# Half of tile 0's down projection moves from pass 7 into tile 1's last stage, in place of constant products

## Chip, cores and metric

One core of one Trainium2 chip runs the whole kernel. The metric is the device time of one execution in microseconds (us), median of several. Everything is float32.

## What is computed

A two-layer model on 256 tokens of width 1024, followed by one more block (names with `_2`). Each of the first two layers ends in a PEER feed-forward: every token picks 8 x 16 = 128 experts, multiplies its activation with 128 gathered rows of table `u`, and sums 128 gathered rows of table `v`:

```python
ub = jnp.take(u, eb, axis=0)
act = jax.nn.gelu(jnp.einsum('thkd,td->thk', ub, xb), approximate=False)
vb = jnp.take(v, eb, axis=0)
return jnp.einsum('thk,thkd->td', gb * act, vb)
```

Behind each PEER stand a layer norm and a gated embedding (`x + sigmoid(x @ gate) * (p @ proj)`). The third block, whose parts the change moves, is

```python
x = x + jnp.concatenate([y_nsa, y_conv, y_gla], axis=-1) @ w_out[i]
h = rms_norm_2(x, ffn_norm_g[i])
x = x + (jax.nn.silu(h @ ffn_w_gate[i]) * (h @ ffn_w_up[i])) @ ffn_w_down[i]
gate = jax.nn.sigmoid(rms_norm_2(x, ple_norm_g[i]) @ ple_w_gate[i])
x = x + (p[i] @ ple_w_proj[i]) * gate
...
return rms_norm_2(x, final_norm_g)
```

`ffn_w_down` is 2816 x 1024: for one tile of tokens, 22 blocks of 128 rows times two halves of 512 columns.

## The kernel before

The 256 tokens are two tiles of 128 (one per partition). The gathered rows set the frame: there are eight **passes** of 128 rows (layer, tile, table u or v), numbered 0 to 7. Pass 6 and pass 7 are table u and table v of layer 2's tile 1. GpSimd issues one gather (512 KB, 128 rows of 4 KB) for each column of picks into one of 12 row slots of the buffer `ROWS` (`issue_gathers`, line 946). VectorE takes a slot when its gather has landed: in a v pass it adds `gate * row` to `XP`, two PSUM banks (`use_row`, line 995). A slot's next gather waits until its row was used, so some 12 gathers are in flight. VectorE's program has calls `gather_some(k)` between its other steps, which use the next k rows.

Beside the passes the engines work on another tile. While VectorE takes the rows of passes 6 and 7, which belong to tile 1, the other engines do the third block of tile 0 (`tails`): the embedding, `mixers_in` (input projections, convolution, gated linear attention, compression), `nsa_attention`, `mixers_out`, and `ffn`. When pass 7's last row is used, `peer_done(7)` does tile 1's layer norm, and the third block of tile 1 follows with nothing beside it: `embed`, `mixers_in`, `nsa_attention`, `mixers_out`, `ffn`, `finish`. This is tile 1's last stage. Each of these functions is a phase; at its end (`end_phase`) TensorE, ScalarE and VectorE meet.

Weights come through a stream in a fixed order (`enter`, `enter_tail`), issued by SyncE's queue alone (`store_and_load`, line 571). While the passes run, the stream has three 2 MB slots, `ring`; behind the last pass it also has the 48 KB per partition of `ROWS` as three more (slots 3, 4 and 5 are row slots 0-3, 4-7 and 8-11). A load waits until its slot's former content was read, and in order: a load that waits holds up all behind it. The first load into `ROWS` waits for the last row of pass 7.

In `ffn` (line 2580) TensorE makes gate and up in six steps of up to 512 columns, turns the product (`FT`), and multiplies it by the down weights: `ffd{tile}{half}{piece}`, with pieces of 8, 8 and 6 blocks. For tile 0 this is 44 products of 128x512, all inside pass 7; VectorE adds both halves to `X` (`add_to_x`, line 2551), the first after 14 more rows, the second after the last row.

`XP` has no use in tile 1's last stage until tile 0's last gate is made there. In some places where TensorE would wait for VectorE or ScalarE the program has products of the identity with a constant, whose result nobody reads:

```python
def keep_warm(n, cols=512):
    for _ in range(n):
        mul(XP[:, 0:cols], ident, CN[:, 0:cols], True, True)
```

There are 5 in `peer_done(7)`, 3 in `embed` of tile 1, 1 + 2 + 2 + 1 + 3 in its `mixers_in`; 1 in a bank of its own ends `nsa_attention`. A product of two 128-row float32 operands appears in the trace as two MATMUL records.

Tile 0's last steps are also in tile 1's last stage. Its RMS norm (`act_rms`, `act_turn_early`, a root) and the turn of `X` for it are in `peer_done(7)`; the 16 products of its gate are two each in steps 0 to 7 of tile 1's `nsa_attention` (`pe_last_gate`, line 2372). The attention works head by head: scores of head i, then the probabilities of head i-1 turned, then the outputs of head i-2. PSUM has six banks, given out in turn: a job waits until the sixth job before it was taken out.

## Time and profile before

| | |
|---|---|
| median of 3 runs | 2253.85 us (2250.35 to 2257.93) |
| profiled execution, its span | 2259.6 us |
| the profiled execution's own time | not listed apart from its span |
| busy in the span | TensorE 68%, VectorE 64%, GpSimd 44%, ScalarE 14% |
| moved by DMA | 760.62 MB, mean 337 GB/s |
| of it gathered rows (queue q0) | 536.94 MB |
| of it weights and the rest (queue q1) | 222.60 MB |
| mean granted TensorE clock | 0.811 of full speed |

Times in the trace count from the start of the span. Pass 7's rows are used from 1699.86 to 1939.2, and tile 1's last stage runs from there to the end at 2259.6. A row of the timeline gives start, duration, engine, line and the operands; in brackets stands the idle time before it and what ended that. "x16" counts records, so it is 8 products of 128x512. In a row of stretches follow busy time (and instructions) of TensorE, its weight loads, VectorE, ScalarE, GpSimd, then the granted clock (1.00 is 2.4 GHz, 0.50 is 1.2 GHz), the DMA share and GB/s.

### The profile page before, as it was taken

The page shows a single profiled execution, that of the slowest core. Times are in us where ns is not written, and L with a number is a line of the kernel's source. Part 1 is how long each engine was busy: PE and PEld are TensorE (multiplying, and loading weights), DVE is VectorE, ACT ScalarE, POOL GpSimd, SP SyncE. Part 2 cuts the span into 40 slices and gives each one's busy share as a digit, 9 for nine tenths or more (in the row PEclk, how much of TensorE's full clock was granted, in tenths as well). Part 3 has the DMA queues.
Part 4 walks back from the last instruction along what each step waited for, and adds up shares of the span by engine and source line. Part 5 has one row for each costly group of instructions (what it writes and reads, how often), then busy time and mean ns, then how long its engine had stood idle before and what let it go on. Part 6 is the DMA issues. An engine that isn't in the chain of part 4 may idle for free. (4 is left out here: it accounts for less than half of the span.)

```text
span 2259.6 us, 17114 instructions
## 1 busy us (share of the span) xinstructions
PE 1527.2 (68%) x5282; PEld 879.4 (39%) x5282; DVE 1450.5 (64%) x3168; ACT 323.1 (14%) x778; POOL 985.0 (44%) x1058
## 2 busy tenths in 40 slices
PE   8987600467656539776573897666576656899998
PEld 7446600222225225422341552235252232376453
DVE  1236898779587875678688468786978676444101
ACT  1220100011112111111120111111321000123111
POOL 0102466667665555566455456653446444000000
PEclk9989855688867669987766899778767877899999
DMA  7436999999999999999999999999989999973672
GB/s 260 85 117 245 394 408 409 337 360 370 371 379 403 404 406 358 361 365 367 407 399 405 365 342 368 375 401 386 391 293 403 399 398 399 366 243 130 242 260 93
DMA packets 268005, 760.62 MB, mean 337 GB/s; under 512 B 21295, under 2 KB 46590, under 8 KB 267275
## 3 DMA queue, kind: packets, MB, share of 16 engines
q0 software_dynamic: 147456, 536.94, 61.8%
q1 hardware_dynamic: 120458, 222.60, 27.8%
q8 instruction: 43, 0.70, 0.1%
q14 instruction: 48, 0.39, 0.0%
HBM read 756.84 MB, written 2.62 MB: 336 GB/s over the span
## 5 line engine op out<-in xcount | busy, mean ns | idle before, releaser
L946 POOL DMA_INDIRECT ROWS<-in_peer_u,IDX x512 | 483.3, 944 | 455.5 <-DVE ROWS L991 266.9
L946 POOL DMA_INDIRECT ROWS<-in_peer_v,IDX x512 | 487.8, 953 | 357.2 <-PE bank L292 121.4
L991 DVE SCALAR_TENSOR_TENSOR ROWS<-ROWS,XP 128x1024 f32<-128x1024 f32 x512 | 602.3, 1215 | 23.7 <-issue 12.3
L995 DVE SCALAR_TENSOR_TENSOR XP<-ROWS,GATE,XP 128x1024 f32<-128x1024 f32 x316 | 405.8, 1284 | 155.9 <-DMA ROWS<-in_peer_v,IDX 133.7
L292 PE MATMUL bank<-ROWS,DG 128*128 128x512 f32 x774 | 380.0, 649 | 94.2 <-DMA ROWS<-in_peer_v,IDX 78.5
L292 PE MATMUL bank<-ring,XT 128*128 128x512 f32 (+6 forms) x912 | 392.7, 589 | 62.3 <-DMA ring<-in_ffn_w_up 32.0
L292 PEld LDWEIGHTS bank<-ring,XT 128*128 128x128 f32 x912 | 185.6, 214 | 249.9 <-issue 179.4
L292 PEld LDWEIGHTS bank<-ROWS,DG 128*128 128x128 f32 x774 | 157.5, 209 | 309.8 <-issue 201.8
L292 PE MATMUL bank<-XT,ring 128*128 128x128 f32 (+2 forms) x1504 | 209.4, 301 | 57.1 <-issue 27.4
L292 PEld LDWEIGHTS bank<-XT,ring 128*128 128x128 f32 (+1 forms) x1504 | 198.3, 204 | 71.8 <-issue 35.7
L307 PE MATMUL bank<-CN,X 128*128 128x128 f32 x128 | 27.1, 384 | 184.9 <-issue 90.7
L391 POOL TENSOR_TENSOR stat<-stat,CN 128x1 f32<-128x1 f32 x5 | 2.8, 552 | 304.6 <-DVE stat L1870 132.5
L292 PE MATMUL bank<-KEYT,QP 128*128 128x128 f32 x128 | 22.0, 333 | 162.9 <-DVEq L472 159.5
L1031 ACT ACTIVATE DG<-CN,GATE 128x128 f32<-128x128 f32 x192 | 71.0, 397 | 326.0 <-PE bank L292 198.6
L307 PEld LDWEIGHTS bank<-CN,X 128*128 128x128 f32 x128 | 22.5, 202 | 197.8 <-issue 197.8
L292 PE MATMUL bank<-ring,FT 128*128 128x512 f32 x132 | 67.2, 669 | 27.6 <-DMA ring<-in_ffn_w_down 19.9
L292 PEld LDWEIGHTS bank<-KEYT,QP 128*128 128x128 f32 x128 | 20.6, 246 | 164.9 <-issue 160.7
L1171 DVE MAX8 TV<-bank 128x8 f32<-128x128 f32 x64 | 14.3, 284 | 87.8 <-PE bank L292 86.7
L292 PE MATMUL bank<-VEC,CN 13*128 13x512 f32 x76 | 46.3, 756 | 30.6 <-DVEq L472 23.3
L292 PE MATMUL bank<-ROWS,XT 128*128 128x512 f32 (+3 forms) x176 | 65.3, 528 | 1.4 <-ACT XT L1847 1.4
L292 PEld LDWEIGHTS bank<-ring,FT 128*128 128x128 f32 x132 | 28.0, 217 | 65.6 <-issue 52.3
L886 POOL TENSOR_SCALAR_AFFINE_SELECT ROWS<-ROWS 128x128 f32<-128x128 f32 x16 | 4.3, 294 | 112.9 <-ACT ROWS L778 112.9
(408 smaller groups left out, 1461.6 us busy)
## 6 DMA issues: line engine op xcount, KB each, us to landing
ring<-in_peer_w_q SPq DMA_DIRECT2D x16, 2048.0 KB
ring<-in_ple_w_gate SPq DMA_DIRECT2D x9, 2048.0 KB
ring<-in_ffn_w_gate SPq DMA_DIRECT2D x8, 2048.0 KB
ring<-in_ffn_w_up SPq DMA_DIRECT2D x7, 2048.0 KB
ring<-in_a_w_in SPq DMA_DIRECT2D x6, 2048.0 KB
ring<-in_w_in SPq DMA_DIRECT2D x6, 2048.0 KB
ring<-in_ffn_w_down SPq DMA_DIRECT2D x6, 2048.0 KB
ROWS<-in_peer_u,IDX POOLq DMA_INDIRECT x512
```

The costliest lines, as they stand in the source:

```text
L292: return mm(out_, lhsT, rhs, start=start, stop=stop, skip_group_check=True)
L307: last = tr(b[:, j * P:(j + 1) * P], src[:, tt, (g + j) * P:(g + j + 1) * P], ident)
L391: G.tensor_tensor(cells, cells, CN[:, at:at + cells.shape[1]], ALU.pow).then_inc(*tick(name_out))
L886: ins = G.affine_select(block_, block_, [[1, P]], ALU.is_ge, zero, base=0, channel_multiplier=-1)
L946: G.indirect_dma_start(ROWBUF[slot(n, c)][:, :], None, tables[table], bass.IndirectOffsetOnAxis(IDX[:, tt, c:c + 1], axis=0)).then_inc(row ...
L991: V.scalar_tensor_tensor(row, row, 1.0, XP[:, :], ALU.mult, ALU.mult, accum_out=ACTV[:, tt, c:c + 1]).then_inc(row_used, 1)
L995: V.scalar_tensor_tensor(XP[:, :], row, gate, XP[:, :], ALU.mult, ALU.add).then_inc(row_used, 1)
L1031: A.activation(DG[tensor_used(n, x) % DIAGS][:, :], ident, ACT.Copy, scale=GATE[:, tt, c:c + 1]).then_inc(diag_ready, 1)
L1171: V.max(vals[:, k, at:at + 8], source(k)).then_inc(*tick("dve_step"))
```

## The change

1. The second half (columns 512 to 1023) of tile 0's down projection leaves `ffn((0,))`: its three weight pieces (8 + 8 + 6 blocks, 5.77 MB), its 22 products and VectorE's add. `FT` now outlives the phase.
2. The three pieces enter tile 1's part of the stream. The first two go to the slots 4 and 5 ahead of everything else, as soon as rows 119 and 123 of pass 7 are used; the third stands behind the compression weights. `TAIL_SLOTS` gives the slots by hand.
3. `first_down(n)` makes the next n of the 22 products into `XP[:, 0:512]`, where `keep_warm` stood: 6 in `peer_done(7)`, 4 in `embed`, 2 + 3 + 4 + 3 in `mixers_in`. The last 3 constant products of `mixers_in` stay, in a bank. VectorE adds the result to tile 0's `X` in `mixers_in`.
4. Tile 0's norm and turn leave `peer_done(7)` and `embed`. In tile 1's `nsa_attention` TensorE turns `X` in step 0, ScalarE squares it ahead of its first step and copies the turned tile in step 1, and the gate's products are in steps 2 to 9. GpSimd takes the root.
5. Buffers: some constants live in `ROWS` until the gathers start, a few scratch tiles share memory.

```diff
-            slot_no.append(n % RING if not last_gather else (n - last_gather[0] + RING) % (RING + MORE))
+            slot_no.append(n % RING if not last_gather else tail_slot(n - last_gather[0]))
...
+TAIL_SLOTS = (4, 5, 3, 0, 1, 2, 4, 3, 0, 1, 2, 4, 5, 3, 0, 1)
...
         last_gather.append(len(stream))
+        enter_down(0, 1, (0, 1))
         enter_tail(1)
...
+        def first_down(n):
+            for _ in range(n):
+                x, k = down_left.pop(0)
+                k0, k1 = DOWN[x]
+                key = f"ffd01{x}"
+                if k == k0:
+                    PE.wait_ge(*landed(key))
+                last = mul(XP[:, 0:512], later["ff_turned"][:, k, :], slot_of(key)[:, k - k0, :], k == 0, k == DOWN[-1][1] - 1)
+                if k == k1 - 1:
+                    last.then_inc(*tick("down_first"))
+                    released[place[key]] = now("down_first")
...
                     elif n >= RING:
-                        sp.wait_ge(row_used, dve_used(len(passes) - 1))
+                        upto = 1 + max(c for c in range(PICKS) if slot(end, c) * D // SLOT == slot_no[n] - RING)
+                        sp.wait_ge(row_used, dve_used(end, sum(c < upto for c in dve_rows[end])))
...
                 if n == 7:
-                    pe_turn(PE, "xt", X, None, tiles=(0,))
                     pe.wait_ge(S("sums_taken"), n // 2 + 1)
-                    keep_warm(5)
+                    first_down(6)
...
                 if behind_rows:
-                    keep_warm(3)
+                    first_down(4)
...
                 if tt == 1:
-                    keep_warm(2)
+                    first_down(4)
                 pe.wait_ge(*nth("k_decayed", 1))
...
                 V.wait_ge(*now("conv_normed"))
+                if tt == 1:
+                    V.wait_ge(S("down_first"), 3)
+                    V.tensor_tensor(X[:, 0, 512:1024], X[:, 0, 512:1024], XP[:, 0:512], ALU.add).then_inc(*tick("first_x"))
...
+                    if (tt, i) == (1, 0):
+                        pe.wait_ge(S("first_x"), 1)
+                        pe_turn(PE, "xt", X, None, tiles=(0,))
...
             def _(act):
+                if tt == 1:
+                    A.wait_ge(S("first_x"), 1)
+                    act_rms("first_ple", (0,), root=False)
                 for i in range(NH + 1):
+                    if (tt, i) == (1, 1):
+                        act_turn_early("ple", 0)
```

**The weight stream at the end of tile 0.** SyncE's queue before, from tile 0's second down piece to the first loads into `ROWS` (L571 is the stream's load; what a load waits for is in brackets):

```order
L571 DMA ring<-in_ffn_w_down 128x8x512 [waits bank_ready5]
L571 DMA ring<-in_ffn_w_down 128x6x512 [waits bank_ready0]
L571 DMA ring<-in_ffn_w_down 128x8x512 [waits down0]
L571 DMA ring<-in_ffn_w_down 128x8x512 [waits down1]
L571 DMA ring<-in_ffn_w_down 128x6x512 [waits bank_ready2]
L571 DMA ring<-in_ple_w_gate 128x8x512 [waits down0]
L571 DMA ring<-in_ple_w_proj 128x2x1024 [waits down1]
L571 DMA ring<-in_ple_w_gate 128x8x512 [waits bank_ready4]
L571 DMA ROWS<-in_w_in 128x8x512 [waits pe_used,row_used] x2
```

and now (L604 is the same load):

```order
L604 DMA ring<-in_ffn_w_down 128x8x512 [waits bank_ready3]
L604 DMA ring<-in_ffn_w_down 128x8x512 [waits bank_ready5]
L604 DMA ring<-in_ffn_w_down 128x6x512 [waits bank_ready0]
L604 DMA ring<-in_ple_w_gate 128x8x512 [waits down0]
L604 DMA ring<-in_ple_w_proj 128x2x1024 [waits down1]
L604 DMA ring<-in_ple_w_gate 128x8x512 [waits bank_ready2]
L604 DMA ROWS<-in_ffn_w_down 128x8x512 [waits pe_used,row_used] x2
L604 DMA ROWS<-in_w_in 128x8x512 [waits pe_used,row_used]
L604 DMA ring<-in_w_in 128x8x512 [waits bank_ready5]
L604 DMA ring<-in_w_in 128x8x280 [waits bank_ready1]
L604 DMA ring<-in_w_in 128x8x512 [waits bank_ready2]
L604 DMA ROWS<-in_w_in 128x8x512 [waits down_first]
```

The three loads of the second half went from between tile 0's down weights and the embedding's weights to behind them: two ahead of the mixers' first weights, the third further down. Three of the mixers' four next loads wait for reads in `embed`, one for `down_first`.

**The decay and state products of tile 1's `mixers_in`.** TensorE before, from the hidden layer of the compression (`FLT`) on: `LA` is the decay's cumulative sum, `KDC` the decayed keys, `QBD` the spread queries, and `XP<-CN` a constant product:

```order
L292 MATMUL bank<-ROWS,FLT 16x256 x16
L292 MATMUL XP<-CN 128x512 x2
L292 MATMUL bank<-CN,LA 128x128
L2030 MATMUL bank<-CN,HX 128x16 x2
L2044 MATMUL bank<-CN,CACC 128x128 x2
L292 MATMUL XP<-CN 128x512 x2
L2050 MATMUL bank<-CN,KDC 128x128
L292 MATMUL XP<-CN 128x512
L292 MATMUL bank<-QBD,KG 128x512
L292 MATMUL bank<-GVS,KDT 128x256
L292 MATMUL bank<-ROWS,FLT 16x256 x16
```

and now, where `XP<-ROWS,FT` and `XP<-ring,FT` are tile 0's down products:

```order
L309 MATMUL bank<-ring,FLT 16x256 x16
L309 MATMUL XP<-ROWS,FT 128x512 x3
L309 MATMUL bank<-CN,LA 128x128
L2048 MATMUL bank<-CN,HX 128x16 x2
L2062 MATMUL bank<-CN,CACC 128x128 x2
L309 MATMUL XP<-ROWS,FT 128x512
L309 MATMUL XP<-ring,FT 128x512 x3
L2068 MATMUL bank<-CN,KDC 128x128
L309 MATMUL XP<-ring,FT 128x512 x3
L309 MATMUL bank<-QBD,KG 128x512
L309 MATMUL bank<-GVS,KDT 128x256
L309 MATMUL bank<-ring,FLT 16x256 x16
```

Two constant products became three ahead of `LA`, two became four ahead of `KDC`, and one became three ahead of `QBD`.

**The first steps of tile 1's `nsa_attention`.** TensorE before, from the first head's scores (`KS`, `KCMP`): `PIN` is tile 0's embedding input, `XP<-ROWS,XT` its gate, `NP` the probabilities:

```order
L292 MATMUL bank<-KS,QT_2 128x256
L292 MATMUL bank<-KCMP,QT_2 128x15
L292 MATMUL bank<-KS,QT_2 128x256
L2395 MATMUL bank<-CN,PIN 128x128 x2
L292 MATMUL XP<-ROWS,XT 128x512 x2
L292 MATMUL bank<-KS,QT_2 128x256
L292 MATMUL bank<-KCMP,QT_2 128x15
L292 MATMUL bank<-KS,QT_2 128x256
L292 MATMUL XP<-ROWS,XT 128x512 x2
L2452 MATMUL bank<-CN,NP_2 128x128 x2
```

and now:

```order
L309 MATMUL bank<-KS,QT_2 128x256
L309 MATMUL bank<-KCMP,QT_2 128x15
L309 MATMUL bank<-KS,QT_2 128x256
L324 MATMUL bank<-CN,X 128x128 x8
L2418 MATMUL bank<-CN,PIN 128x128 x2
L309 MATMUL bank<-KS,QT_2 128x256
L309 MATMUL bank<-KCMP,QT_2 128x15
L309 MATMUL bank<-KS,QT_2 128x256
L2478 MATMUL bank<-CN,NP_2 128x128 x2
L2479 MATMUL bank<-CN,NP_2 15x128
L2484 MATMUL bank<-CN,NP_2 128x128 x2
L309 MATMUL bank<-KS,QT_2 128x256
```

The turn of tile 0's `X` (8 transposes, two banks) stands in step 0, the gate's products are gone from steps 0 and 1, and two pairs of them follow behind the last scores.

## Rows read from the trace of the kernel before

**Rows 1.** The chain that ended last; start us, us, what.

```profile
1914.87 22.95 DMA ROWS<-in_peer_v,IDX
```

**Rows 2.** Busy time, granted clock, DMA share, GB/s in the last stretch of pass 7.

```profile
1900.00:1940.00 40.00, 24.25 (x44) 9.84 (x44) 25.92 (x22) 0.00 (x0) 7.50 (x8) 0.79 1.03 397
```

**Rows 3.** DMA queues from 1892 to 1932: packets, MB, share of 16 engines.

```profile
q0 software_dynamic: 2829, 10.31, 65.7%
q1 hardware_dynamic: 2826, 5.69, 37.6%
```

**Rows 4.** DMA queues from 1706 to 1720.

```profile
q0 software_dynamic: 1565, 5.70, 102.2%
```

**Rows 5.** Timeline, VectorE, pass 7's end; start us, us, engine, line, what [idle before].

```profile
1937.91 1.29 DVE L995 SCALAR_TENSOR_TENSOR XP<-ROWS,GATE,XP 128x1024 f32<-128x1024 f32 x1 [0.79 <-DMA ROWS<-in_peer_v,IDX]
...
1939.11 0.68 DVE L2551 TENSOR_TENSOR X<-X,bank 128x512 f32<-128x512 f32 x1
```

**Rows 6.** Timeline, SyncE's DMA queue.

```profile
1835.60 67.13 SPq L571 DMA_DIRECT2D ring<-in_ffn_w_down  x6
...
1939.23 11.85 SPq L571 DMA_DIRECT2D ROWS<-in_w_in  x3
```

**Rows 7.** Timeline, TensorE, tile 0's down projection.

```profile
1891.77 5.42 PE L292 MATMUL bank<-ring,FT 128*128 128x512 f32 x12 [2.01 <-DMA ring<-in_ffn_w_down]
1906.68 9.68 PE L292 MATMUL bank<-ring,FT 128*128 128x512 f32 x16 [9.49 <-DMA ring<-in_ffn_w_down]
```

**Rows 8.** Timeline, tile 1's last norm.

```profile
1940.38 5.04 PE L292 MATMUL bank<-VEC,CN 13*128 13x512 f32 x8 [2.48 <-DVEq L472]
...
1945.35 1.97 PE L307 MATMUL bank<-CN,X 128*128 128x128 f32 x8
1946.08 1.40 DVE L454 SCALAR_TENSOR_TENSOR X<-Y,stat,bank 128x512 f32<-128x512 f32 x2
1946.56 2.18 ACT L1847 ACTIVATE XT<-bank,GAINS 128x128 f32<-128x128 f32 x8 [2.81 <-PE bank L307]
...
1947.11 5.60 PE L292 MATMUL XP<-CN 128*128 128x512 f32 x10
```

**Rows 9.** Busy time and granted clock where TensorE runs at 1.2 GHz.

```profile
1704.40:1714.00 9.60, 8.11 (x16) 4.16 (x17) 9.11 (x13) 4.70 (x12) 6.21 (x7) 0.51 1.03 407
...
1942.60:1949.40 6.80, 6.80 (x15) 3.44 (x14) 4.52 (x13) 2.63 (x11) 0.00 (x0) 0.50 1.05 389
...
2232.80:2236.20 3.40, 3.36 (x4) 1.51 (x5) 0.15 (x1) 1.26 (x3) 0.54 (x1) 0.51 0.00 0
```

**Rows 10.** Timeline, TensorE, from the PLE gate to the mixers' turn.

```profile
1971.66 2.74 PE L292 MATMUL XP<-CN 128*128 128x512 f32 x6
...
1974.49 1.98 PE L292 MATMUL bank<-VEC,CN 13*128 13x512 f32 x4
...
1977.38 1.31 PE L1779 MATMUL bank<-CN,Y 128*128 128x128 f32 x8
```

**Rows 11.** Timeline, TensorE, decay and states in the mixers.

```profile
2024.93 1.98 PE L292 MATMUL XP<-CN 128*128 128x512 f32 x4
...
2027.17 0.49 PE L292 MATMUL bank<-CN,LA 128*128 128x128 f32 x2 [0.25 <-DVE LA L2262]
...
2028.08 1.88 PE L292 MATMUL XP<-CN 128*128 128x512 f32 x4
...
2032.04 1.12 PE L292 MATMUL bank<-QBD,KG 128*128 128x512 f32 x2 [0.34 <-DVE QBD L2278]
```

**Rows 12.** Timeline, first steps of tile 1's attention.

```profile
2047.13 1.28 ACT L2488 ACT_TABLE_LOAD   x1 [2.67 <-DVEq L472]
2049.34 0.51 ACT L2488 ACTIVATE NP<-NP,NMX 128x256 f32<-128x256 f32 x1 [0.93 <-DVE NMX L2523]
...
2050.63 0.36 ACT L322 ACTIVATE PTT<-bank 128x256 f32<-128x256 f32 x1
```

**Rows 13.** Timeline, TensorE, end of the first head's outputs.

```profile
2058.90 0.43 PE L292 MATMUL bank<-VCMP,NPC 15*128 15x64 f32 x2
```

More of the change, by code:

```diff
@@ L244, in enter_ple2, with enter_down @@
                 enter(f"ple2_proj{tt}", cols(a["ple_w_proj_2"][0], 0, D))
+        def enter_down(tt, cb, pieces=(0, 1, 2)):
+            for i in pieces:
+                k0, k1 = DOWN[i]
+                enter(f"ffd{tt}{cb}{i}", cols(a["ffn_w_down_2"][0], cb * 512, cb * 512 + 512)[:, k0:k1, :])
         def enter_tail(tt):
@@ L270, in slot_view @@
             return ring[slot_no[n]][:, 0:k * m].rearrange("p (k m) -> p k m", k=k)
-        taken, released = [0], {}
+        taken, released = set(), {}
         def landed(key):
             n = place[key]
-            assert n == taken[0], (key, n, taken[0])
-            taken[0] += 1
+            assert n not in taken, (key, n)
+            taken.add(n)
             return S(f"weight_in{slot_no[n]}"), 16 * (slot_use[n] + 1)
@@ L1902, in tails @@
                 }
+                later["ff_turned"] = sb("FT", [P, FF // P, P], F32, st)
                 later["bias"] = (kept["BIAS"], meetings[0])
@@ L2666, in _ @@
                 take_step(steps - 1)
+                if tiles == (0,):
+                    for e in range(steps):
+                        A.wait_ge(bank_free(f"ft{e}0"), turn(f"ft{e}0"))
             def close_first(e):
@@ L2701, in _ @@
                         close_first(e)
+                if tiles == (0,):
+                    gather_some(14)
+                    V.wait_ge(bank_ready("d00"), turn("d00"))
+                    V.tensor_tensor(X[:, 0, 0:512], X[:, 0, 0:512], result("d00")[:, :], ALU.add).then_inc(bank_free("d00"), 1)
+                    gather_some(PICKS)
+                    V.wait_ge(bank_free("d00"), turn("d00"))
+                    return
                 for tt in tiles:
```

92 lines of the change are left out of this document (49 added, 43 removed).

## The prediction

> **What bounds the kernel now.** I read the chain of waits first. Through pass 7 it alternates between one row of VectorE and a gather's landing, 22.95 us at a time [rows 1]: the gathered rows set the time there, and behind 1939.2 the chain is TensorE's almost without a break. The busy times by stretch say which resource the rows wait for: in the last 40 us of pass 7 the DMA engines are full at 397 GB/s while TensorE has 24.25 and VectorE 25.92 us of work [rows 2]. The view of the DMA queues shows how they share: q0 (rows) and q1 (weights) moved the same number of packets, 2829 and 2826, 10.31 and 5.69 MB [rows 3]. With q1 silent, q0 alone moved 5.70 MB in 14 us [rows 4], 0.407 MB/us, so a row of 0.524 MB takes 1.29 us, about VectorE's 1.29 us for it. With q1 at work q0 gets 10.31 / 40 = 0.258 MB/us, a row each 2.03 us; VectorE's 1.29 + 0.79 of waiting gives 2.08 [rows 5]. I take 2.06.
>
> **Pass 7.** The change takes 22 products and 5.77 MB out of it. TensorE's work is not what it waits for: only the transfers can shorten it. But packets alternate, so the rows' speed does not depend on how much q1 still has to bring, only on whether it has anything. The question is whether q1 falls silent before the last row.
>
> Tile 0's third down piece has landed at 1891.77, and the next, 2 MB, at 1906.68 [rows 7]: 14.9 us for a piece of 2 MB beside the rows. In the new stream those 14.9 us bring the embedding's first gate half (to 1906.7). The projection, 1.05 MB, follows in packets that I take as 4 KB, its contiguous run: 256 packets, beside as many of q0 (10.31 MB / 2829 = 3.64 KB each), 0.93 MB, together 1.98 MB at 0.400 MB/us, 5 us (to 1911.7). The second gate half lands at 1926.6. The next load, the second half's first piece, waits for row 119. Row 127 starts at 1937.91 [rows 5], row 119 eight rows of 2.06 us sooner, 1921.4, and is used at 1922.7. So that load is issued 3 to 4 us before q1 would run dry, the one behind it (row 123) as well, and q1 has work until the last row, as before. **No time comes out of the missing 5.77 MB:** what leaves pass 7 is replaced by later weights. What does change: the projection's larger packets now fall before the last row. In its 5 us q0 moves 0.93 instead of 1.28 MB, 1.3 us later; none of it if its packets are no larger. VectorE's add behind the last row goes, 0.68 us [rows 5]. Sum +0.6 us (bounds -0.7 and +0.6).
>
> The Trainium skill, page "DMA: Bandwidth & Descriptors", section "Queues, rings and completion order", says that each DMA engine goes round its queues packet by packet. By that rule, the trace agrees (2829 beside 2826 packets [rows 3]); a split by bytes wanted would instead give the first rival's time.
>
> In SyncE's queue nothing comes late behind the new loads. Before, the down pieces were issued from 1835.60 and three loads into `ROWS` from 1939.23 on [rows 6]; now the mixers' second to fourth load wait for reads in `embed`, which is over when the vectors start at 1974.49 [rows 10]. The first product that needs one of them has 32 products of 128 columns (7 us) ahead of it behind the turn, and a 2 MB load takes 5.3 us at the full 397 GB/s [rows 2].
>
> **Tile 1's last norm.** TensorE sets this phase's length: VectorE's last step ends at 1947.5, TensorE's products run from 1940.38 to 1952.55 [rows 8]. Its work at full clock: 8 records of the vectors, 8 transposes, 10 records of constants. A record of 512 columns is 0.43 us at 2.4 GHz (7 us for 16), a transpose 0.11. That is 3.4 + 0.9 + 4.3 = 8.6 us, and 6.8 us of the stretch ran at 1.2 GHz [rows 9], half of them lost: 12.0. Now: 8 + 12 records, no transposes, 8.6 us. The clock: TensorE will have been idle since 1897, so it starts at 1.2 GHz. After the idle 16 us before 1704.4 it stayed there for 9.6 us, of which the first 3.4 held only 8 transposes [rows 9], so 6.2 of full work. I take 5.3 us (between the 3.4 us of the shortest such stretch at 2232.8 and the 6.8 [rows 9], and near 6.2), half lost: 8.6 + 2.7 = 11.3. **-1.0 us** (bounds: -1.8 with 3.4 us; +5 if it lasts to the phase's end). VectorE and ScalarE lose their small steps for tile 0 here, which lay beside TensorE's.
>
> **Embedding and the mixers' head.** Three constant products begin at 1971.66, the vectors at 1974.49, the turn at 1977.38 when VectorE is ready [rows 10]. Now four down products (4 x 0.86) end at 1975.1, the vectors (1.9) at 1977.0, two more products at 1978.7: the turn is 1.3 us later. The place was filled to its brim. **+1.3 us** (0.8 to 1.6).
>
> **Decay and states.** The constant products at 2024.93 now are three, to 2027.5, and the decay product started at 2027.17 [rows 11]: 0.35 later. From 2028.08 + 0.35 four products (instead of two) end at 2031.9; the decayed keys, which VectorE has before the queries that it brings at 2032.0 [rows 11], have been there by then, so their transpose starts and three products (instead of one) follow to 2034.6. The next product, which started at 2032.04 on VectorE's word [rows 11], now waits for TensorE: **+2.5 us** (0.35 if the places had slack that the rows hide, 2.6 at most). VectorE's new add (0.7 us) lies in its wait for `go`, which comes later still.
>
> **Attention.** No product goes away: 16 for the gate before and now. New are 8 transposes (0.9 us) and a hole in front. ScalarE squares tile 0's `X` first (1.25 us), and its table load (1.28, at 2047.13) then ends at 2049.7, so the first Exp, at 2049.34 before, is 0.36 later; it took 1.29 us and the copy behind it 0.36 [rows 12]. Then come the eight copies of the turned tile, 2.18 us in `peer_done` [rows 8], to 2053.5, ahead of the second head's Exp. They free the banks of the turn: by the rotation of six, the first head's second transpose pair wants the first of these banks, and the third head's scores want the second. So those scores start at 2053.55. Then: scores of two banks 1.28, two gate products 1.72, transposes 0.55, outputs 1.28: 2058.4, where that point was 2059.3 with two more pairs (3.44 us) behind it done [rows 13]. Net 3.44 - 0.9 = **+2.6 us** (+0.9 if the hole were filled, +2.6 as worked out). Behind it nothing gains: TensorE had no wait up to the end of this phase, and the two pairs in steps 8 and 9 are plain extra length. The output projection, the feed-forward and `finish` keep their work.
>
> **Sum.** 0.6 - 1.0 + 1.3 + 2.5 + 2.6 = +6.0 us, against the profiled execution's span of 2259.6: 2265.6. The span lies 5.8 us over the median of the runs, so I put the sum on the median: 2253.9 + 6.0 = **2259.9 us**, +0.27%. About 0.3% (6.8 us) is what a measurement of this kernel can tell from no change.
>
> **Rivals.**
> - *Pass 7 ends sooner.* The DMA engines are full [rows 2], and 5.77 MB at 0.400 MB/us are 14.4 us. If the rows got all of that, the sum would be -14.4 - 0.7 + 5.4 = -9.7: 2244. For it: pass 7 is bound by bytes. Against: equal packets [rows 3] and the weights that move up. It decides if q1 is silent for over 20 us before the last row. In between: were q1 silent from 1926.6 on, some 7 rows would go at 1.3 instead of 2.06 us, 5 us less, and the whole near +1.
> - *The places had slack.* If half of the delays in the norm, the mixers and attention do not arrive, +2 to +3: 2256.
> - *The clock falls as well.* In the attention's hole TensorE has some 1.2 us of work in 3; the like of it before 2232.8 was followed by 3.4 us at 1.2 GHz [rows 9]. That adds 1.7 us (3.4 if it lasts twice as long): 2261.6 to 2263.3, slower by 0.34 to 0.42%. And if the norm's clock stays low to its end, 2265.9.
> - *It does nothing measurable* because the first rival's partial form meets the tail's losses: 2254.9.
>
> The Trainium skill, page "TensorE: Matmul & The Clock Gate", section "Why this matters for your kernels", warns of idle gaps between bursts of matmuls, which drop the clock. It speaks against this change, which leaves TensorE idle from 1897 to the norm. By that rule, the trace agrees (0.51 of the clock behind the idle 16 us before 1704.4 [rows 9]).
>
> **Chances.** Forecast (+3 to +8) 0.52, of it 0.32 under 6.8; clock as well 0.18, slower; slack 0.10, same; partial gain 0.10, nearly all same; pass 7 sooner 0.10, faster. So faster 0.11, same 0.50, slower 0.39. The range leaves out the full first rival and the norm at low clock throughout, and goes from 2247 to 2266.
>
> **What would show it.** Right: rows still each 2.06 us to the last; the last add's time minus 1 to plus 1 us of 1939; granted clock 0.5 in the first us of `peer_done(7)`; the queries' product 2.5 us later behind its phase's start; a hole of 2 to 3 us in TensorE's first attention steps, and the phase 2.6 us longer. Wrong: rows spaced 1.3 us at the end of pass 7 (first rival), or a TensorE that waits for weights in `embed` or the mixers.

## Result and profile after

Over 22 runs of each kernel the change gave 2267.97 us (median) against 2258.82 us for the kernel before: a ratio of 1.004, 95% interval 1.0026 to 1.0054, so **+9.0 us (5.9 to 12.2), slower** by 0.4%. Forecast were +6.0 us and 2259.9 us, with a range from 2247 to 2266. The kernel before, 2253.85 us in the three runs shown ahead of the prediction, was itself 5 us slower in these 22, of which the three are a part.

The profiled execution of the change has a span of 2275.1 us (own time 2276.86), the one of before 2259.6. Before pass 7 both do nearly the same work, and those parts differ from one execution to the next: pass 7's first row starts at 1699.9 us in one and 1709.9 us in the other, and between 1689 and 1710 us in the fourteen executions of this study. So I compare stage by stage from pass 7's first row on. Each number is the distance between two landmarks of a profile: VectorE's first row, the end of its last row, TensorE's first vector product of the last norm, the embedding's turn (the last eight 128x128 records), the mixers' turn, the product of `QBD`, attention's first scores, the output's turn, the feed-forward's turn, `finish`'s turn, the end.

| stage, us | before | after | difference | forecast |
|---|---|---|---|---|
| pass 7, first row to last row's end | 239.34 | 236.92 | -2.42 | +1.3 |
| last row's end to first vector product | 1.18 | -0.77 | -1.95 | -0.68 |
| tile 1's last norm | 12.17 | 13.89 | +1.72 | -1.0 |
| embedding, to the mixers' turn | 24.83 | 26.36 | +1.53 | +1.3 |
| mixers, to the product of `QBD` | 54.66 | 56.89 | +2.23 | +2.5 |
| to attention's first scores | 15.17 | 15.47 | +0.30 | 0 |
| attention | 45.18 | 49.17 | +3.99 | +2.6 |
| output projection | 17.20 | 17.21 | 0.0 | 0 |
| feed-forward | 121.32 | 123.00 | +1.68 | 0 |
| `finish` | 28.69 | 27.11 | -1.58 | 0 |
| sum | 559.74 | 565.25 | +5.5 | +6.0 |

The differences of feed-forward and `finish` are the clock's scatter: a stretch at 1.2 GHz costs some 1.7 us and lies in `finish` in one execution, in the feed-forward in the other. The table gives +5.5 us and the medians +9.0. What is missing, 3.5 us, is as large as what the later runs differ from their own tables by (-5 to +5 us). Whether it lies ahead of pass 7 stays open, and so does its cause.

**Pass 7.** The timeline of the change (VectorE, then SyncE's DMA queue) answers to [rows 5, 6]. Columns as there.

```profile
1929.88 1.29 DVE L1028 SCALAR_TENSOR_TENSOR XP<-ROWS,GATE,XP 128x1024 f32<-128x1024 f32 x1 [0.76 <-DMA ROWS<-in_peer_v,IDX]
1931.92 1.29 DVE L1028 SCALAR_TENSOR_TENSOR XP<-ROWS,GATE,XP 128x1024 f32<-128x1024 f32 x1 [0.75 <-DMA ROWS<-in_peer_v,IDX]
1933.55 5.33 DVE L1028 SCALAR_TENSOR_TENSOR XP<-ROWS,GATE,XP 128x1024 f32<-128x1024 f32 x4 [0.34 <-DMA ROWS<-in_peer_v,IDX]
1939.35 1.29 DVE L1028 SCALAR_TENSOR_TENSOR XP<-ROWS,GATE,XP 128x1024 f32<-128x1024 f32 x1 [0.47 <-DMA ROWS<-in_peer_v,IDX]
```

```profile
1905.81 0.37 SPq L604 DMA_DIRECT2D ring<-in_ple_w_gate  x1
1933.24 6.04 SPq L604 DMA_DIRECT2D ROWS<-in_ffn_w_down  x2
```

And the DMA queues of the change from 1932 to 1936, which answer to [rows 3]:

```profile
q0 software_dynamic: 438, 1.58, 99.2%
q1 hardware_dynamic: 32, 0.05, 3.3%
```

Rows go 2.04 us apart, then four in 5.33 us with no wait between them, then 2.04 again. For these four us q1 had next to nothing (the last 32 packets of the gate half), and the first down piece, issued at 1933.24, brought data only from 1936.8 on. I had this load issued 3 to 4 us ahead of q1's end; it came about 1 us behind it. The weights ahead of it followed tile 0's third down piece, which had landed when this row of TensorE starts:

```profile
1900.36 5.42 PE L309 MATMUL bank<-ring,FT 128*128 128x512 f32 x12 [1.22 <-DMA ring<-in_ffn_w_down]
```

**The norm.** TensorE in the change, which answers to [rows 8], and stretches of it, which answer to [rows 9]:

```profile
1946.00 7.19 PE L309 MATMUL bank<-VEC,CN 13*128 13x512 f32 x8 [40.23 <-DVEq L502]
1953.12 6.93 PE L309 MATMUL XP<-ROWS,FT 128*128 128x512 f32 x12
```

```profile
1949.00:1952.00 3.00, 3.00 (x4) 1.05 (x4) 2.42 (x10) 0.20 (x1) 0.00 (x0) 0.50 1.05 388
...
1954.00:1956.00 2.00, 2.00 (x4) 0.83 (x3) 0.04 (x1) 0.00 (x0) 0.00 (x0) 0.50 1.04 384
1956.00:1957.00 1.00, 1.00 (x4) 0.48 (x3) 0.00 (x0) 0.00 (x0) 0.00 (x0) 0.90 0.41 154
```

Eight vector records take 7.19 us, where the same eight take 3.69 at 2.4 GHz (e11 below): all of them ran at 1.2 GHz (0.50), and so did the first 3 us of the down products. TensorE was at 1.2 GHz for 10.2 us of the phase, and I had 5.3. It is the lowest figure among the executions with TensorE idle that long: e1 and e3 below have 12.4 and 12.6 us.

**The full places.** TensorE in the change, which answers to [rows 10, 11]:

```profile
1979.00 3.60 PE L309 MATMUL XP<-ROWS,FT 128*128 128x512 f32 x8
1982.52 1.98 PE L309 MATMUL bank<-VEC,CN 13*128 13x512 f32 x4
1984.43 1.98 PE L309 MATMUL XP<-ROWS,FT 128*128 128x512 f32 x4
1986.25 1.04 PE L1797 MATMUL bank<-CN,Y 128*128 128x128 f32 x8
...
2040.57 2.74 PE L309 MATMUL XP<-ring,FT 128*128 128x512 f32 x6
2043.14 1.02 PE L309 MATMUL bank<-QBD,KG 128*128 128x512 f32 x2
```

No brackets, so no waits: the turn and the product of `QBD` start when the products ahead of them end.

**Attention.** TensorE and ScalarE in its first steps, which answer to [rows 12, 13], and a stretch of them:

```profile
2059.89 1.09 PE L324 MATMUL bank<-CN,X 128*128 128x128 f32 x8
...
2063.55 0.44 PE L2484 MATMUL bank<-CN,NP 128*128 128x128 f32 x2 [0.59 <-ACT XT L1865]
2064.58 0.70 PE L309 MATMUL bank<-KS,QT 64*128 64x256 f32 x2 [0.59 <-ACT XT L1865]
...
2066.23 3.27 PE L309 MATMUL XP<-ROWS,XT 128*128 128x512 f32 x4
```

```profile
2062.37 2.15 ACT L1865 ACTIVATE XT<-bank,GAINS 128x128 f32<-128x128 f32 x8
```

```profile
2064.50:2069.50 5.00, 4.92 (x12) 2.43 (x13) 1.32 (x9) 3.04 (x15) 0.00 (x0) 0.66 0.02 7
```

Both waits end with ScalarE's copies of the turned tile. Together they are 1.2 us; I had a hole of 2 to 3 us. Behind them four gate records take 3.27 us, not 1.9: the clock has fallen.

### The profile page after: what moved, and what is told of

Its sections match the earlier page's. It is cut to its first block and busy times, and to the rows that moved or that the text cites. A ratio compares the mean times of both kernels' runs of the same rounds, so it can differ in the third digit from the quotient of the medians.

```text
span 2275.1 us, 17061 instructions
## 1 busy us (share of the span) xinstructions
PE 1524.6 (67%) x5254; PEld 881.9 (39%) x5254; DVE 1449.8 (64%) x3163; ACT 322.7 (14%) x777; POOL 982.1 (43%) x1059
## 5 line engine op out<-in xcount | busy, mean ns | idle before, releaser
L309 PE MATMUL bank<-ROWS,DG 128*128 128x512 f32 x774 | 385.2, 656 | 87.9 <-DMA ROWS<-in_peer_v,IDX 76.7
L309 PE MATMUL bank<-ring,XT 128*128 128x512 f32 (+6 forms) x944 | 401.4, 583 | 62.2 <-DMA ring<-in_ffn_w_up 30.7
L309 PE MATMUL bank<-XT,ring 128*128 128x128 f32 (+1 forms) x1520 | 218.1, 306 | 51.5 <-issue 34.7
L309 PEld LDWEIGHTS bank<-XT,ring 128*128 128x128 f32 x1520 | 206.1, 210 | 67.0 <-issue 45.4
L309 PE MATMUL bank<-ROWS,XT 128*128 128x512 f32 (+1 forms) x144 | 56.2, 546 | 0.0
L309 PEld LDWEIGHTS bank<-VEC,CN 13*128 13x128 f32 x76 | 16.8, 233 | 96.3 <-issue 96.2
L2739 DVE SCALAR_TENSOR_TENSOR SGF<-bank,stat,SGF 128x512 f32<-128x512 f32 (+1 forms) x12 | 8.4, 703 | 70.9 <-PE bank L309 70.9
```

What stands on the lines that cost most here:

```text
L309: return mm(out_, lhsT, rhs, start=start, stop=stop, skip_group_check=True)
L2739: V.scalar_tensor_tensor(g, result(f"u{e}{tt}")[:, 0:wide[e]], rms_cells(tt)[0], g, ALU.mult, ALU.mult).then_inc(*tick("gated"))
```

## Experiments

The runs came in three series, each with its kernels in turns with the kernel before on one chip; differences are against before in the same series, from its ratio. The kernel before had a median of 2252.24 us with e1 to e4, 2261.02 with e5 to e8 and 2261.79 with e9 to e12: absolute times do not compare across series.

| run | total against before, us | ratio (95%) | pass 7 | row's end to vectors | norm | to mixers' turn | to `QBD` | attention |
|---|---|---|---|---|---|---|---|---|
| before | | | 239.34 | 1.18 | 12.17 | 24.83 | 54.66 | 45.18 |
| the change | +9.0 | 1.004 (1.0026 to 1.0054) | 236.92 | -0.77 | 13.89 | 26.36 | 56.89 | 49.17 |
| e1 half left out | -2.0 | 0.9991 (0.9975 to 1.0006) | 234.82 | -0.80 | 14.92 | 24.83 | 54.68 | 45.30 |
| e2 more constants | +2.3 | 1.001 (0.9994 to 1.0025) | 238.22 | 1.17 | 14.73 | 26.36 | 56.90 | 45.17 |
| e3 turn in mixers | +4.5 | 1.002 (1.0006 to 1.0034) | 237.82 | -0.77 | 15.09 | 26.36 | 56.90 | 46.96 |
| e4 warm start | +4.3 | 1.0019 (1.0005 to 1.0032) | 237.63 | -0.77 | 15.11 | 26.37 | 56.89 | 47.52 |
| e5 all held | +2.0 | 1.0009 (0.9994 to 1.0024) | 229.07 | -0.80 | 16.85 | 26.37 | 56.89 | 47.53 |
| e6 before held | -5.2 | 0.9977 (0.9963 to 0.9991) | 236.11 | 1.63 | 12.17 | 24.83 | 54.69 | 45.18 |
| e7 warm to start | +6.1 | 1.0027 (1.0014 to 1.004) | 238.26 | -0.78 | 12.23 | 26.37 | 56.89 | 50.94 |
| e8 split held | +1.4 | 1.0006 (0.9991 to 1.0021) | 234.41 | -0.74 | 14.90 | 24.83 | 54.67 | 46.88 |
| e9 full vectors | -6.3 | 0.9972 (0.9953 to 0.9992) | 238.52 | 1.18 | 10.40 | 24.82 | 54.68 | 45.18 |
| e10 change, full vectors | -2.5 | 0.9989 (0.9972 to 1.0007) | 236.94 | -0.78 | 10.42 | 25.98 | 56.89 | 49.24 |
| e11 held, late add | -6.3 | 0.9972 (0.9952 to 0.9993) | 237.54 | 0.41 | 10.54 | 24.83 | 57.26 | 45.19 |
| e12 held, late add, full vectors | -10.0 | 0.9956 (0.9938 to 0.9974) | 237.38 | 0.71 | 8.60 | 24.83 | 54.66 | 45.18 |

Stages are those of one profiled execution each. The stage in front of attention was 15.05 to 15.55 us in all; the feed-forward (120.9 to 121.3, or 122.6 to 123.0) and `finish` (27.1, or 28.7) moved with the clock's scatter alone. So did the 57.26 us of e11: its trace has the granted clock at 0.50 from 1967.8 to 1974.4, in the mixers' first products, and nothing of its edit lies there.

**e1, the half left out.** The kernel before without tile 0's second half of the down projection (its loads, products and add), so that tile 0's `X` lacks that half; the constants and the rest stay.

```diff
-            for cb in range(2):
+            for cb in range(1 + tt):
                 for i, (k0, k1) in enumerate(((0, 8), (8, 16), (16, 22))):
...
```

> The kernel before without the second half of tile 0's down projection: its three loads (5.77 MB), its 22 products and its add are left out (tile 0's second half of X lacks them), and nothing is put in tile 1's last stage. Mine (packets alternate, later weights move up): the embedding's weights move into the freed time and the weights' queue goes silent only some 10 to 13 us before the last row; 6 to 9 rows then come each 1.33 us instead of 2.06, so pass 7 is 4 to 7 us shorter between its first row and its last, the add's 0.7 us goes too, and the last stage keeps its length within 3 us (its first phase at the lower clock). Total 2 to 8 us under before. Rival (pass 7 is bound by bytes, all 5.77 MB count): pass 7 is 13 to 15 us shorter. Rival (nothing moves since the projection's larger packets eat it): pass 7 within 1 us.

Pass 7 became 4.5 us shorter and the step to the vectors 2.0 us: 5.77 MB taken away bring 6.5 us at most. From 1920.06 on seven rows went without a wait:

```profile
1918.33 1.29 DVE L995 SCALAR_TENSOR_TENSOR XP<-ROWS,GATE,XP 128x1024 f32<-128x1024 f32 x1 [0.66 <-DMA ROWS<-in_peer_v,IDX]
1920.06 9.24 DVE L995 SCALAR_TENSOR_TENSOR XP<-ROWS,GATE,XP 128x1024 f32<-128x1024 f32 x7 [0.44 <-DMA ROWS<-in_peer_v,IDX]
```

Seven rows at 0.72 us less each are 5 us. So the rows gain by the time in which q1 is silent, not by bytes.

**e2, more constants.** The kernel before with the change's counts of products, as constants.

```diff
-                    keep_warm(5)
+                    keep_warm(6)
...
-                    keep_warm(3)
+                    keep_warm(4)
...
-                    keep_warm(2)
+                    keep_warm(4)
```

(and 1 to 2, 2 to 3, 1 to 3 at the other places of the mixers)

> The kernel before with only the counts of the constant products changed to those of the down products: 5, 3, 1, 2, 2, 1 become 6, 4, 2, 3, 4, 3. Mine (the places were full): the norm's phase +0.9 us, from the embedding's start to the mixers' turn +1.3 to 1.7, from there to the queries' product +2.2 to 2.5; the last stage 4.4 to 5.1 us longer, pass 7 unchanged but for its own scatter of 3 us. Rival (the places had slack, the loss of the changed kernel is elsewhere): the last stage within 1.5 us of before.

Embedding and mixers are those of the change to 0.01 us: +1.53 and +2.24. The 8 more products are 6.9 us of work and cost 4.6 in norm, embedding and mixers; the short waits of [rows 10, 11] took in the rest. What was moved into the places plays no part. The norm grew by 2.56 us: 0.86 for the product, the rest clock. Its eight vector records took 7.12 us, all at 1.2 GHz, against 5.04 in [rows 8]:

```profile
1934.14 7.12 PE L292 MATMUL bank<-VEC,CN 13*128 13x512 f32 x8 [2.95 <-DVEq L472]
```

The granted clock was 0.50 for 10.2 us there, as long as in the change, though TensorE had been idle for 2.95 us only.

**e3, turn in the mixers.** The change with tile 0's square, turn and copies at the mixers' end, in place of the three constants, and the gate's products in steps 0 to 7 again.

```diff
-                    keep_warm_in_bank("warm", 3)
+                    pe.wait_ge(S("first_x"), 1)
+                    pe_turn(PE, "xt", X, None, tiles=(0,))
...
```

> The changed kernel with tile 0's square, turn and root taken out of tile 1's attention and put at the end of its mixers, where three constant products stood; the gate's products are back in steps 0 to 7. Mine (hole in the attention, transposes there, and the clock that fell behind the hole): the attention from its first scores to the output projection's turn goes from 49.2 to 45.2 us, the end of the mixers stays within 0.5 us, the stage is 3.5 to 4.5 us shorter than in the changed kernel. Rival (the hole is on no path and only the clock's scatter made the 49.2): the attention at 47 us or more. Total against before: +3 to +7 us.

```profile
2039.98 0.70 PE L309 MATMUL bank<-KS,QT 64*128 64x256 f32 x2 [2.38 <-ACTq L502]
...
2041.75 3.33 PE L309 MATMUL XP<-ROWS,XT 128*128 128x512 f32 x4
```

Attention fell from 49.17 to 46.96, 1.8 above before. The hole is gone from attention, but TensorE now waits 2.38 us for ScalarE's copies just ahead of it, and the first gate records behind take 3.33 us instead of 1.9: the 1.8 are the clock.

**e4, warm start.** The change with 15 constant products in a bank, started when row 117 is used.

```diff
+                if tiles == (0,):
+                    PE.wait_ge(row_used, dve_used(7, 117))
+                    keep_warm_in_bank("warm", 15)
```

> The changed kernel with 15 constant products added, behind row 117 of pass 7, so that TensorE works until close to the last row. Mine (TensorE's idle 40 us are why the norm's phase starts at 1.2 GHz): the 8 records of the vectors and 12 of the down products take 9 to 11 us instead of 13.9 from the phase's start to the embedding's turn, everything behind unchanged; stage 3 to 5 us shorter than in the changed kernel if the constants end before the last row. Rival (the clock falls there whatever TensorE did before, as in the kernel before, where it worked until 1937.9): 12.5 to 14 us, no gain.

The norm stayed at 15.11 us, the vectors at 7.19. The products had ended at 1927.97, though, and the phase began at 1932.17, so the run did not answer its question. It shows that 4.20 us of idle time do as badly as 40. Attention took 47.52 us with the change's own program: the same two waits as in the change, but no low clock behind them, as the gate's first four records show:

```profile
1932.17 7.19 PE L309 MATMUL bank<-VEC,CN 13*128 13x512 f32 x8 [4.20 <-DVEq L502]
...
2053.25 1.99 PE L309 MATMUL XP<-ROWS,XT 128*128 128x512 f32 x4
```

**e5, all held.** The change; its two early pieces and the embedding's second gate half wait for the last row.

```diff
-TAIL_SLOTS = (4, 5, 3, 0, 1, 2, 4, 3, 0, 1, 2, 4, 5, 3, 0, 1)
+TAIL_SLOTS = (4, 5, 2, 3, 0, 1, 2, 4, 3, 0, 1, 2, 4, 5, 3, 0, 1)
...
         enter_down(0, 1, (0, 1))
+        enter("ple_gate11_1", cols(a["ple_w_gate"][1], 512, D))
...
-                        upto = 1 + max(c for c in range(PICKS) if slot(end, c) * D // SLOT == slot_no[n] - RING)
+                        upto = PICKS
...
```

> The change, with the embedding's second gate half and the two early pieces of the down projection held until the last row of pass 7 has been used (the two pieces first, the gate half behind them). In the profile of the change q1 was silent for 4 us only (1932 to 1936.8) and 4 rows went at 1.33 instead of 2.05 us. Theory (what counts is how long q1 has nothing to do before the last row): q1 now falls silent when the projection has landed, near 1917, 25 us before the last row's end; the 12 rows behind it then go at 1.33 us instead of 2.05 (4 of them did already), 8 x 0.72 = 5.8 us less; from pass 7's first row to its last row's end about 231 us (236.9 in the change, 239.3 before); the first piece lands about 7 us behind the phase's start, where its products are wanted at 7.2, so the norm waits 0 to 1.5 us. Total against the kernel before: +1 to +4 us (the change +4 to +9). Rival (the rows have another limit, as VectorE or the gathers' issue): pass 7 stays at 235 to 237 us, total +5 or more.

Queue q0 from 1908 to 1920 (q1 has no row there, it moved nothing), VectorE's rows, and TensorE in the norm:

```profile
q0 software_dynamic: 1352, 4.92, 102.7%
```

```profile
1907.24 18.51 DVE L1030 SCALAR_TENSOR_TENSOR XP<-ROWS,GATE,XP 128x1024 f32<-128x1024 f32 x14 [0.48 <-DMA ROWS<-in_peer_v,IDX]
```

```profile
1924.95 7.19 PE L311 MATMUL bank<-VEC,CN 13*128 13x512 f32 x8 [31.28 <-DVEq L504]
1933.79 8.18 PE L311 MATMUL XP<-ROWS,FT 128*128 128x512 f32 x12 [1.64 <-DMA ROWS<-in_ffn_w_down]
```

Fourteen rows in 18.51 us: pass 7 took 229.07 us, 7.85 less than in the change. It is the length of q1's silence that counts. In attention, as in e4, no low clock followed the two waits (47.53 us). 1.64 us came back as the wait for the held piece, and the clock stayed low for longer behind it; still the change with this is about level with before, +2.0 us.

**e6, before, held.** The kernel before, its weights for the embedding held until the last row is used. Nothing of the change is in it.

```diff
+                    if n == place["ple_gate11_0"]:
+                        sp.wait_ge(row_used, dve_used(len(passes) - 1))
                     before = [m for m in range(n) if slot_no[m] == slot_no[n]]
```

> The kernel before, with the embedding's first gate half (and so all weights behind it) held until pass 7's last row has been used; the 22 products and their 5.77 MB stay in pass 7. Theory: no gain, since the down projection's pieces keep q1 busy until 1932 and the rows' own transfers have landed by 1936; pass 7 239 us (238.5 to 239.5) from first row to last row's end, total within 1 us of the kernel before. Rival (holding weights back is itself what helps, whatever is moved): pass 7 two to four us shorter, total -2 to -4 us. If the weights come late behind it, the embedding or the mixers wait, and the total is +1 to +5 us.

My theory was wrong and the rival right. Queues q0 and q1 of this kernel from 1932 to 1936:

```profile
q0 software_dynamic: 382, 1.37, 86.3%
q1 hardware_dynamic: 78, 0.14, 9.2%
```

Here q1 had all but run out by 1933 and the last four rows went in 5.29 us: pass 7 -3.2 us, total -5.2 us (-8.4 to -2.0), and no stage behind it pays, since the embedding's first gate product comes 15 us after the last row, as without the hold. The moved products were not needed for the gain.

**e7, warm to the start.** e4 with 16 products from row 119 on.

> The change with 16 constant products in a bank, started when row 119 of pass 7 has been used (with 15 from row 117 on they ended 4.2 us before the norm's phase), so that TensorE is busy right up to the phase's first product, or 1 us into it. Theory A (the clock falls because TensorE stands idle ahead of the phase): no stretch at 1.2 GHz in the phase, which then takes 8.9 us of work plus 1 to 3 of waits: last row's vectors to the embedding's turn 10.5 to 12 us (13.9 in the change, 15.1 in the run with 15 constants), total 2 to 3 us less than the change. Theory B (the phase's 13-row vector products by themselves let the clock fall): granted clock still 0.5 for 7 to 11 us from the phase's start or shortly behind it, the phase 14 to 15 us, total as the change.

```profile
1930.80 16.50 PE L309 MATMUL bank<-CN 128*128 128x512 f32 x32 [23.28 <-DVE XP L1028]
1947.92 5.65 PE L309 MATMUL bank<-VEC,CN 13*128 13x512 f32 x8 [0.63 <-DVEq L502]
```

```profile
1942.00:1945.00 3.00, 3.00 (x9) 1.33 (x8) 1.85 (x2) 0.00 (x0) 0.00 (x0) 1.00 1.04 393
...
1950.00:1956.00 6.00, 6.00 (x8) 2.13 (x7) 5.25 (x13) 0.20 (x1) 0.00 (x0) 0.50 1.05 388
```

Each theory holds for a part. The vectors start at 2.4 GHz, and the norm is 12.23 us, 1.7 to 2.9 us less than in the change and e4. But with TensorE never idle for more than 0.63 us the clock fell all the same, less than 2 us into the vector products, for over 6 us, as before ([rows 9]: 6.8 us). The total, +6.1 us, is not better than the change's by more than the intervals allow; attention met two low stretches (50.94).

**e8, split, held.** The first piece (8 products) stays in pass 7; 14 products take the places of 14 constants, count for count; the turn is in the mixers as in e3, the loads are held as in e5.

```diff
-        enter_down(0, 1, (0, 1))
+        enter_down(0, 1, (1, 2))
+        enter("ple_gate11_1", cols(a["ple_w_gate"][1], 512, D))
...
-                    first_down(6)
+                    first_down(5)
...
-                    first_down(4)
+                    first_down(2)
...
```

> A split of the moved work: the first of the three pieces (8 of the 22 products, 2.1 MB) stays in pass 7 in a bank of its own; the other 14 products stand exactly in the places of the 14 constant products that ran before the three at the mixers' end (5, 3, 1, 2, 2, 1), and tile 0's turn stands in the place of these three, not in attention. The two pieces and the embedding's second gate half wait for pass 7's last row. Theory (the loss is the 8 surplus products, the hole and the turn in attention; the gain is q1's silence before the last row): embedding, mixers' head, decay and attention as before (24.8, 54.7, 45.2 us, each 0 to 1.7 more where the clock falls), q1 silent for 8 us before the last row, pass 7 235 to 237 us, the norm within 1 us of before; total -3 us against the kernel before (-6 to 0). Rival (the bytes that come back behind the last row cost what they gave): total 0 to +3 us, with TensorE waiting for the pieces in the norm or for the gate half in the embedding.

Embedding and mixers are back at 24.83 and 54.67, so the surplus of 8 products was their whole loss. Pass 7 is 4.9 us shorter. The norm gives 2.7 us back (cold clock, and 1.45 us of waiting for the held piece), attention and feed-forward 1.7 us of clock each: +1.4 us, no gain. I had expected -3.

**e9 and e10, vectors of 128 rows.** The table of the 13 vectors gets 128 rows, the others (rows of `x`) multiplied by 0; e9 on the kernel before, e10 on the change.

```diff
-        VEC = sb("VEC", [VECTORS, D])
+        VEC = sb("VEC", [P, D])
...
-            pick = ident[0:VECTORS, vector_of[which]:vector_of[which] + 1].broadcast_to([VECTORS, P])
+            pick = ident[:, vector_of[which]:vector_of[which] + 1].broadcast_to([P, P])
...
```

> The kernel before with one thing changed: the table of the 13 vectors has 128 rows (115 of them rows of x, multiplied by 0), so that every product that spreads a vector has operands of 128 rows instead of 13; results and columns are the same, and one load of 0.47 MB is added at the start. In the run with TensorE busy up to the norm's first product the clock still fell 2 us into the four vector products and stayed at 1.2 GHz for 6.8 us. Theory (products of 13 rows do not hold the clock): no stretch at 1.2 GHz in tile 1's last norm, which goes from 12.2 us to 8.8 to 9.5 (first vector product to the embedding's turn), total -3 to -4 us, a little more if earlier norms gain as well. Rival (the clock falls there for the light work ahead of the phase or for chance): 12.2 us and 6.8 us at 1.2 GHz as before, total 0 to +1.

> The change with the same table of 128 rows. In the change the whole 7.2 us of the vector products ran at 1.2 GHz, and 3 us of the down projection's products behind them too. Theory (TensorE starts cold after its idle time, and products of 13 rows do not bring the clock up, those of 128 rows do within some 3.4 us): the clock is back at 2.4 GHz 3 to 4 us behind the first vector product, the norm goes from 13.9 or 15.1 to 10.5 to 12 us; total 3 to 5 us under the change. Rival (a fixed time of 7 to 11 us after an idle time, whatever is multiplied): the norm stays at 13.9 to 15.1.

TensorE in e10, which has the change's 40 us of idle time ahead of the norm, and two stretches of it:

```profile
1936.78 5.43 PE L309 MATMUL bank<-VEC,CN 128*128 128x512 f32 x8 [40.64 <-DVEq L502]
1942.05 5.31 PE L309 MATMUL XP<-ROWS,FT 128*128 128x512 f32 x12
```

```profile
1938.00:1940.00 2.00, 2.00 (x4) 0.81 (x3) 1.93 (x3) 0.00 (x0) 0.00 (x0) 0.50 1.05 386
...
1941.00:1943.00 2.00, 2.00 (x6) 0.85 (x5) 1.79 (x7) 0.00 (x0) 0.00 (x0) 1.00 1.06 390
```

The clock is back within 4 us of the first vector product (10.2 in the change), and the norm takes 10.42 us instead of 13.89. In e9 it takes 10.40 instead of 12.17: the low stretch is shorter (some 3 us, at the start, behind 2.97 us of idle time) but not gone as I had expected. The totals, -6.3 and -2.5 us, are better than the norm's 1.8 and 3.5 us account for, and I do not know where the rest comes from. The mean granted clock of the whole execution was higher as well: 0.813 to 0.817 in e9's twelve runs against 0.801 to 0.813 in the kernel before's of the same series, and 0.805 to 0.816 in e10 against 0.798 to 0.809 in the change. Whether the vector products ahead of pass 7 bring time too is not shown. They need not be all of it: e11 below, with 13 rows, is also 4.7 us better than its stages.

**e11, held, late add.** e6, with the add of tile 0's second half moved behind the last row's sums.

```diff
+                if n == 7:
+                    d_ready, d_free, d_turn, d_bank = later["d10"]
+                    V.wait_ge(d_ready, d_turn)
+                    V.tensor_tensor(X[:, 0, 512:1024], X[:, 0, 512:1024], d_bank[:, :], ALU.add).then_inc(d_free, 1)
+                    V.wait_ge(d_free, d_turn)
+                    V.sem_inc(S("x_whole"), 1)
...
```

> The kernel before with its weights for the embedding held until pass 7's last row (alone: pass 7 3.2 us shorter, total -5.3 us) and the add of tile 0's second half of the down projection moved behind the last row's sums, into the norm's phase, where tile 0's turn and ScalarE's square wait for it; nothing else of the change is in it. Theory (what the change gained at the phase's start is the add's place, not the moved products): the first vector product comes 0.8 us before the last row's end instead of 1.6 behind it, 2.0 to 2.4 us less; the norm as before (12.2 us, at most 0.7 more); total -6 to -8 us. Rival (the vectors' products were not what the norm waited for, VectorE's 0.69 us come back behind): total as with the hold alone, -4 to -6 us.

The vectors come 0.41 us behind the last row's end, 1.2 earlier than in e6, not 2.4: the down products themselves end there. TensorE goes from them straight to the vectors, which ran at 2.4 GHz, and the clock fell in the constants instead:

```profile
1932.13 3.69 PE L292 MATMUL bank<-VEC,CN 13*128 13x512 f32 x8
1935.75 1.09 PE L307 MATMUL bank<-CN,X 128*128 128x128 f32 x8
1936.68 6.15 PE L292 MATMUL XP<-CN 128*128 128x512 f32 x10
```

**e12, held, late add, full vectors.** e11 and e9 together.

> All three on the kernel before: weights held, late add, vectors of 128 rows. Theory: the three add up, the norm at 9 to 10 us (VectorE's own chain of 7.2 us and the constants behind it set it then), total -8 to -12 us against the kernel before. Rival (VectorE's chain or the held loads set the next phase's start): total -5 to -8 us.

```profile
1929.37 3.60 PE L292 MATMUL bank<-VEC,CN 128*128 128x512 f32 x8
1932.80 1.04 PE L307 MATMUL bank<-CN,X 128*128 128x128 f32 x8
1933.68 4.46 PE L292 MATMUL XP<-CN 128*128 128x512 f32 x10
```

```profile
1926.00:1929.00 3.00, 3.00 (x9) 1.32 (x8) 2.90 (x4) 0.00 (x0) 0.00 (x0) 1.00 0.01 5
1929.00:1933.00 4.00, 4.00 (x12) 1.80 (x11) 3.51 (x7) 2.25 (x3) 0.00 (x0) 1.00 0.73 232
1933.00:1938.00 5.00, 5.00 (x19) 2.56 (x18) 3.52 (x9) 2.65 (x11) 0.00 (x0) 1.00 1.04 402
```

The granted clock is 1.00 throughout. The norm takes 8.60 us, its work at 2.4 GHz, and the kernel is 10.0 us (5.9 to 14.0) faster than before: 2250.6 against 2261.79 us. It beats both kernels and moves no product.

## Why the prediction was wrong

**The base.** The first miss is the number to which the sum was added. "The span lies 5.8 us over the median of the runs, so I put the sum on the median": three runs gave 2253.85, 22 runs gave 2258.82, nearer to the profiled span of 2259.6. The sum on the span would have been 2265.6. Of the 8.1 us between forecast and measured time 5.0 are this base, and 3.1 the difference between the kernels. A median of three with a spread of 7.6 us was worth no more than the one profiled execution, and the range had no term for it.

**Pass 7, +0.6 forecast, -4.4 measured.** The mechanism held: equal packets, and a gain only while q1 is silent (e1, e5). The step that failed is "that load is issued 3 to 4 us before q1 would run dry". The issue itself came as forecast, 223.4 us behind pass 7's first row (222.8 forecast), but q1 ran dry at 222 us instead of 226.7. Tile 0's third down piece had landed 1.4 us sooner than in the kernel before, and the embedding's weights behind it, for which I had 34.8 us (two halves of 14.9, and 5), took about 32. The load's data began 3.6 us after its issue; four rows went at 1.33 us, 2.9 us less. The term for the projection's larger packets was about right: from 1912 to 1916 q1 moved 232 packets of 3.5 KB, and three rows took 7.16 us (1912.48 to 1919.64) instead of 6.1. The add's removal was priced at the add, 0.68 us; the wait of the vectors for the phase's end went with it, 1.95 us in all. e1 has neither the add nor anything in its place and starts its vectors as early (-0.80); with the add moved but the products kept (e11) they start at +0.41, so both have to leave.

**The norm, -1.0 forecast, +1.7 measured.** I saw the cold start but sized the low stretch at 5.3 us; it was 10.2. The 5.3 came from three stretches, two of which held products of 128 rows only (from 1707.8 and from 2232.8), while 13-row products stand at the head of this phase: with 128 rows the same phase behind the same idle time had the clock back within 4 us (e10). The idle time has a part in it, but 40 us were not needed. With 13 rows the phase ran at 1.2 GHz for 6.8 us behind 0.63, 1.31 and 2.48 us of idle time (e7, e6, before), for 10.2 behind 2.95 (e2), and for 10.2 to 14.5 behind 4.2 to 40 us (the change and e1, e3, e4, e5, e8), one execution each. A slip of the sum is in it too: 12.0 to 11.3 us is -0.7, not -1.0. The bounds (-1.8 to +5) did hold +1.7.

**Embedding and mixers, +3.8 forecast, +3.76 measured.** Right, shown by e2 with constants alone and by e8 with the surplus gone. The rival of slack, beyond what the rows showed, falls.

**Attention, +2.6 forecast, +4.0 measured.** The transposes and the hole (two waits on ScalarE's copies) gave 2.3 us, as e4 and e5 show without the low clock; the other 1.7 are the low clock, which I had as a rival with a chance of 0.18. Of five executions with this attention three had it (the change, e10, and e7 for twice as long) and two did not (e4, e5), behind the same waits; in e3 it followed a wait of 2.38 us ahead of the phase. So the rival was likelier than 0.18 and far from certain, and what decides between the two stays open.

**The rivals.** Pass 7 by bytes (-9.7) falls with e1: all bytes gone bring 4.5 us there. Its in-between form (some 7 rows, 5 us less, the whole near +1) happened in part: four rows, 2.9 us, and the whole did not come near +1. That the stages add up to +5.5 against +6.0 is luck: pass 7 came out 5.0 us better than forecast, the norm 2.7 and attention 1.4 us worse. What remains of the +9.0 us is not found.

The page "TensorE: Matmul & The Clock Gate" of the Trainium skill ("Why this matters for your kernels") warns of idle gaps between bursts of matmuls. The norm's phase agrees in its direction: 12.23 us behind 0.63 us of idle time, 13.89 to 15.11 behind 40 and 4.2 us (e7 beside the change and e4).

## What to carry to other kernels

Where gathers and weights share the DMA engines packet by packet, ask how long the weights' queue is silent ahead of the last row: hold loads that are not needed yet, before moving work (-5.2 us for one wait, e6). Products that stand in places of filler need the same count as the filler: each one more costs up to its full 0.86 us there (8 more cost 4.6 us, e2). Where a short phase of TensorE has the granted clock at 0.5, look at the rows of its operands: padding 13 rows to 128 cost no columns and made the norm 1.8 to 3.5 us shorter (three pairs of profiled executions: e9 beside before, e10 beside the change, e12 beside e11). Against a difference of 0.3%, three runs are no base for an absolute number.

## Not expected of the hardware

- TensorE's clock fell, or stayed low, with the last norm's eight records of 13 rows. With TensorE busy at 2.4 GHz to 0.63 us ahead of them, it was at 1.2 GHz less than 2 us into them (e7); behind 40 us of idle time it stayed there through all 7.19 us of them and 3 us of products of 128 rows, and with 128 rows throughout it was back within 4 us (the change and e10); straight behind other products they ran at 2.4 GHz and the clock fell behind them (e11), and with 128 rows it did not fall (e12). The four records of 13 rows ahead of the mixers ran at 2.4 GHz (1.98 us, the change).
- A load on q1, whose queue was all but empty, brought its first data 3.6 us after its issue (1933.24 to 1936.8), while q0 took all 16 engines (438 packets in 4 us, against 288 or so with q1 at work). With the rows done, in e6, first data came within 2 us (issued at 1939.98, packets between 1941 and 1942).
- VectorE's last rows went from 2.04 to 1.32 us each, 14 in a row (e5 beside the change), with nothing changed but what q1 has to do.
